# Dilated attention with key rows gathered and transposed per residue, and 32 array columns per head pair at dilation 16

## What was changed

The keys of dilation 4 and 16 are no longer read with a stride. `turned_rows` lists 29 turns: two query tiles, for each residue at dilation 4 two gathers (128 and 64 rows), three tiles for dilation 1, and one gather of 128 rows for each of the 16 residues. SyncE loads each by a strided access of `k_rows`; a turn puts the keys of one residue, contiguous, into a ring of three (`k_t`) or into `k_t1` (dilation 1). Four turns come before the loop and 25 are items, 9 of them in dilation 4 and 16 in dilation 16; with the 48 units there are 73 items. At dilation 16 `q16` holds 32 columns per head pair, and each pair's scores go to their own 32 partitions of the result; the sums take the 32 transposed weights of a pair as stationary and the pair's 128 value columns as moving, so that the result needs no turning back. Half of it belongs to the other head; two VectorE operations keep the right half with a mask of even and odd heads (`even`), and the "back" items are gone. The second chunk of keys at dilation 4 is padded with zeros to 128 rows for the sums.

```diff
+def turned_rows():
+    four = [("K4", r, c) for r in range(4) for c in range(2)]
+    return [("Q", t, 0) for t in range(OWN_TILES)] + four + [("K1", t, 0) for t in range(OWN_TILES + 1)] + \
+        [("K16", r, 0) for r in range(16)]
...
+    if kind == "K4":
+        return io["k_rows"][(TILES - NEAR) * P:].rearrange("(j d) c -> j d c", d=4)[chunk * P:P + chunk * HD, at]
+    return io["k_rows"].rearrange("(j d) c -> j d c", d=16)[:, at]
...
+FIRST_TURNS = 4
...
 def mix_items():
-        items.append(("unit", x))
-        if x.dilation == 4 and x.i >= 3 and far:
-            items.append(("key", far.pop()))
+        if x.dilation == 4:
+            items.append(("unit", x))
+            if x.pair >= 2 and x.r < 3:
+                items.append(("turn", ahead.pop(("K4", x.r + 1, x.pair - 2))))
+            elif x.r == 3 and x.pair:
+                items.append(("turn", ahead.pop(("K1", x.pair - 1, 0))))
+        elif x.dilation == 16:
+            if x.r == 0:
+                items.append(("turn", ahead.pop(("K16", 0, 0))))
+            if x.r < 15:
+                items.append(("turn", ahead.pop(("K16", x.r + 1, 0))))
+            items.append(("unit", x))
...
-        k_t = [sb(f"k_t{two}", [P, 2, SEQ]) for two in range(2)]
+        k_t = sb("k_t", [P, 3, 4, P + OWN // 4])
+        k_t1 = sb("k_t1", [P, 4, (OWN_TILES + 1) * P])
-        q16 = sb("q16", [P, 4, 4, P])
+        q16 = sb("q16", [P, 4, 4, 32])
...
 -                if 4 <= n < TURNS + 4:
+                if n - 4 < FIRST_TURNS:
                     sp.wait_ge(rows_turned, n - 3)
-                elif n >= 4:
-                    sp.wait_ge(score_full, place["key", near - 1 - (n - 4 - TURNS)] + 1)
+                else:
+                    sp.wait_ge(score_full, place["turn", n - 4] + 1)
...
-            for n in range(4, TURNS):
-                load_rows(n)
+            sp.wait_ge(padded, 2)
             for r in (0, 1):
                 load_4(r)
-            load_rows(TURNS)
-            load_rows(TURNS + 1)
+            for n in range(4, 8):
+                load_rows(n)
             sp.dma_start(og[:], io["hg_onorm_g"].broadcast_to([P, HGW])).then_inc(og_landed, 16)
...
-            for n in range(TURNS + 4, TURNS + 6):
+            for n in range(8, 12):
                 load_rows(n)
             load_4(2)
             sp.dma_start(bias1[:], io["bias1"]).then_inc(bias_landed[1], 16)
             sp.dma_start(v1[:], io["v_rows"][(TILES - OWN_TILES - 1) * P:].rearrange("(t p) c -> p t c", p=P)
                          ).then_inc(v1_landed, 16)
-            for n in range(TURNS + 6, OWN_TILES + TILES):
+            load_4(3)
+            for n in range(12, 17):
                 load_rows(n)
-            load_4(3)
...
             for r in range(3, 16):
+                if r + 14 < len(turns):
+                    load_rows(r + 14)
                 load_16(r)
...
 -            pool.memset(q16[:], 0.0).then_inc(q16_cleared, 1)
-                for pair in range(4):
-                    out = q16[:, r % 4, pair, pair * 32:(pair + 1) * 32].rearrange("p (h q) -> p h q", h=2)
...
+                for half in range(2):
+                    x = pool.tensor_tensor(q16[:, r % 4, :, half * 16:(half + 1) * 16], q_t[:, :, r::16],
+                                           half_of[:, half:half + 1].unsqueeze(2).broadcast_to([P, 4, 16]), ALU.mult)
...
 +            dve.memset(v4[HD:P, :, 1], 0.0).then_inc(padded, 1)
+            dve.memset(pt_sb[HD:P, :, 1], 0.0).then_inc(padded, 1)
+            dve.tensor_reduce(even[:, 0:1], ident[:].rearrange("p (b two c) -> p b two c", two=2, c=16)[:, :, 0], AX.XY, ALU.add
+                              ).then_inc(parity_set, 1)
+            dve.wait_ge(parity_set, 1)
+            dve.tensor_scalar(even[:, 1:2], even[:, 0:1], -1.0, 1.0, ALU.mult, ALU.add).then_inc(parity_set, 1)
...
-                        for two in range(2):
-                            last = dve.tensor_copy(k_t[two][:, :, n * P:(n + 1) * P], halves_of(bank)[two])
-                        last.then_inc(score_read, 1)
+                        dve.tensor_copy(turned_into(n), turned_from(bank, n)).then_inc(score_read, 1)
+                        dve.wait_ge(score_read, s + 1)
+                        dve.engine_nop().then_inc(k_t_ready, 1)
...
-                        dve.tensor_copy(o16_t[:, x.r - 3:x.r + 1], o_acc[0:HD, x.group % 2].rearrange(
-                            "p (r c) -> p r c", c=P)).then_inc(sums16_read, 1)
+                        dve.tensor_scalar(o16_even[:], group[:, :, 0:HD], even[:, 0:1], None, ALU.mult).then_inc(even_kept, 1)
+                        dve.wait_ge(even_kept, x.group - 3)
+                        dve.scalar_tensor_tensor(o16[:, x.r - 3:x.r + 1, 0:HD], group[:, :, HD:], even[:, 1:2], o16_even[:],
+                                                 ALU.mult, ALU.add).then_inc(sums16_read, 1)
...
                      for pair in range(4):
-                        mm = pe.matmul(out, q16[:, x.r % 4, pair], k_t[pair // 2][:, pair % 2, x.r::16], start=(pair == 0), stop=(pair == 3))
+                        mm = pe.matmul(out[pair * 32:(pair + 1) * 32], q16[:, x.r % 4, pair], k_t[:, (4 + x.r) % 3, pair, 0:P],
+                                       start=True, stop=True)
...
-                    mm = pe.matmul(out, q4[:, x.r, x.pair], k_t[x.pair // 2][:, x.pair % 2, near * P + x.r::4], start=True, stop=True)
+                    turn_ready(pe, ("K4", x.r, 1))
+                    mm = pe.matmul(out, q4[:, x.r, x.pair], k_t[:, x.r % 3, x.pair], start=True, stop=True)
...
 -                    for h in range(HEADS):
-                        cols = slice(h * 16, (h + 1) * 16)
-                        mm = pe.matmul(bank[0:HD, x.r % 4 * P + h * 16:x.r % 4 * P + (h + 1) * 16],
-                                       v16[:, x.r % 3, h * HD:(h + 1) * HD], pt_sb[:, x.ring, 0, cols], start=True, stop=True)
+                    for pair in range(4):
+                        rows = slice(pair * 32, (pair + 1) * 32)
+                        mm = pe.matmul(bank[rows, x.r % 4 * P:(x.r % 4 + 1) * P], pt_sb[:, x.ring, 0, rows],
+                                       v16[:, x.r % 3, pair * P:(pair + 1) * P], start=True, stop=True)
...
-                    for c, (lo, hi) in enumerate(x.chunks):
-                        v = v4[0:hi - lo, x.r % 2, c, cols] if x.dilation == 4 else v1[:, x.t + c, cols]
-                        mm = pe.matmul(bank[:, cols], pt_sb[0:hi - lo, x.ring, c], v, start=(c == 0),
-                                       stop=(c == len(x.chunks) - 1))
+                    for c in range(2):
+                        v = v4[:, x.r % 2, c, cols] if x.dilation == 4 else v1[:, x.t + c, cols]
+                        mm = pe.matmul(bank[:, cols], pt_sb[:, x.ring, c], v, start=(c == 0), stop=(c == 1))
```

More of the change, by code:

```diff
@@ L377, in _ @@
             for n in range(4):
-                sp.dma_start(places["rows"][:, n], rows_of(io, n)).then_inc(ahead["rows"][n], 16)
+                sp.dma_start(rows_into(places["rows"], n), rows_of(io, n)).then_inc(ahead["rows"][n], 16)
             for s in range(2):
@@ L838, in mix_items @@
 def mix_items():
-    units, far = [Unit(u) for u in range(UNITS)], list(range(TILES - NEAR))
+    turns = turned_rows()
+    ahead = {x: n for n, x in enumerate(turns) if n >= FIRST_TURNS}
     items = []
-    for x in units:
-        if x.dilation == 1 and x.i in (0, 5):
-            items.append(("back", x.i // 5))
-        items.append(("unit", x))
-        if x.dilation == 4 and x.i >= 3 and far:
-            items.append(("key", far.pop()))
-    assert not far
+    for x in [Unit(u) for u in range(UNITS)]:
+        if x.dilation == 4:
[11 more added lines that the diff above has]
+        else:
+            items.append(("unit", x))
+    assert not ahead
     return items
@@ L888, in mix @@
         pt_sb = sb("pt_sb", [P, 4, 2, P])
-        o16_t = sb("o16_t", [HD, 16, P])
+        even = sb("even", [P, 2])
+        o16_even = sb("o16_even", [P, 4, HD])
         o16 = sb("o16", [P, 16, OW])
@@ L998, in group_read, with turn_ready, turned_into, turned_from @@
                 eng.wait_ge(sums_read, g + 1 if g < 4 else g - 3)
-        def halves_of(bank):
-            return [bank[:, two * 2 * P:(two + 1) * 2 * P].rearrange("p (k c) -> p k c", k=2) for two in range(2)]
+        turns = turned_rows()
+        def turn_ready(eng, what):
+            n = turns.index(what)
+            eng.wait_ge(*((k_staged, n - OWN_TILES + 1) if n < FIRST_TURNS else (k_t_ready, n - FIRST_TURNS + 1)))
+        def turned_into(n):
+            kind, at, chunk = turns[n]
+            if kind == "K1":
+                return k_t1[:, :, at * P:(at + 1) * P]
+            return k_t[:, (at if kind == "K4" else 4 + at) % 3, :, chunk * P:P + chunk * HD]
+        def turned_from(bank, n):
+            return bank.rearrange("p (k c) -> p k c", k=4)[:, :, 0:HD if turns[n][2] else P]
         def beside(attention, recurrence):
@@ L1400, in stage_k @@
```

(17 more changed lines are left out.)

56 lines of the change are left out of this document (25 added, 31 removed).

## What the kernel has to compute

```python
DILATED_PATTERNS = ((128, 1), (512, 4), (2048, 16))

def dilated_branch(q, k, v, window, dilation, slopes):
    ...
    qb = split(q)             # positions with equal residue mod d form a subsequence
    kx = with_prev(split(k))
    vx = with_prev(split(v))
    s = jnp.einsum('bdhnqe,bdhnke->bdhnqk', qb, kx) * (1.0 / math.sqrt(E_))
    ...
    s = jnp.where(valid, s + bias, NEG)
    lse = jax.nn.logsumexp(s, axis=-1)
    p = jnp.where(valid, jnp.exp(s - lse[..., None]), 0.0)
    o = jnp.einsum('bdhnqk,bdhnke->bdhnqe', p, vx)
    ...
    return o, lse
```

## Baseline

| what | value |
|---|---|
| median of 3 runs | 986.82 us (981.12 to 1023.36) |
| the profiled execution: time | 986.29 us |
| its span (core 6, the slowest) | 984.5 us |
| its fastest core (core 0) | 959.3 us |
| PE (TensorE) busy | 914.2 us, 93% |
| DVE (VectorE), ACT (ScalarE), POOL (GpSimd) busy | 530.2, 448.6, 71.6 us |

### One profiled run, no edit

How to read it: one execution, slowest core, us unless ns; L and a number is a source line. 1 busy time by engine, 2 the same in 40 slices (tenths; PEclk the granted TensorE clock), 3 DMA queues, 4 the chain that set the end, 5 groups by cost and what they waited for, 6 DMA issues and landing times. The chain is left out here.

```text
span 984.5 us, 12840 instructions; the slowest of 8 cores (959.3 to 984.5 us)
## 1 busy us (share of the span) xinstructions
PE 914.2 (93%) x4756; PEld 774.1 (79%) x4756; DVE 530.2 (54%) x982; ACT 448.6 (46%) x760; POOL 71.6 (7%) x121
## 2 busy tenths in 40 slices
PE   5896999999999999999979899996888989999998
PEld 4685888888788888888767799874667879989896
DVE  5646557547653775475646422327555755555463
ACT  4445356446544754374434332334346335444351
POOL 0000100011001100110023333101000000000000
PEclk9899999999999999999988975667889999999999
DMA  7864265454424453342376212125633244455651
GB/s 233 262 194 161 85 214 175 149 170 162 161 97 162 176 171 103 117 155 97 131 201 227 76 49 65 33 67 191 237 120 136 87 171 168 174 179 194 214 184 43
DMA packets 40156, 147.50 MB, mean 150 GB/s; under 512 B 9504, under 2 KB 9888, under 8 KB 28960
## 3 DMA queue, kind: packets, MB, share of 16 engines
q1 hardware_dynamic: 34048, 135.69, 41.4%
q10 hardware_dynamic: 6048, 11.01, 3.0%
HBM read 133.54 MB, written 13.14 MB: 149 GB/s over the span
## 5 line engine op out<-in xcount | busy, mean ns | idle before, releaser
L762 PE MATMUL ctx_acc<-ctx_w_hi,ctx_a_hi 128*128 128x512 f32 x592 | 235.7, 398 | 21.5 <-DVE ctx_w_lo L595 12.1
L762 PE MATMUL ctx_acc<-ctx_w_lo,ctx_a_hi 128*128 128x512 f32 x592 | 233.4, 394 | 0.0
L762 PE MATMUL ctx_acc<-ctx_w_hi,ctx_a_lo 128*128 128x512 f32 x592 | 233.1, 394 | 0.0
L577 DVE TENSOR_TENSOR ctx_w_lo<-raw,ctx_w_hi 128x2048 fp32r<-128x2048 f32 x44 | 100.8, 2291 | 104.9 <-ACT ctx_w_hi L430 104.9
L762 PEld LDWEIGHTS ctx_acc<-ctx_w_hi,ctx_a_hi 128*128 128x128 f32 x592 | 113.1, 191 | 46.0 <-issue 17.2
L762 PEld LDWEIGHTS ctx_acc<-ctx_w_hi,ctx_a_lo 128*128 128x128 f32 x592 | 113.0, 191 | 24.4
L762 PEld LDWEIGHTS ctx_acc<-ctx_w_lo,ctx_a_hi 128*128 128x128 f32 x592 | 113.1, 191 | 23.4
L1966 DVE TENSOR_TENSOR fin_w_lo<-raw,fin_w_hi 128x2048 fp32r<-128x2048 f32 x42 | 95.2, 2290 | 62.6 <-ACT fin_w_hi L1892 62.6
L1892 ACT ACTIVATE fin_w_hi<-raw 128x2048 fp32r<-128x2048 f32 x42 | 79.0, 1906 | 54.6 <-PE fin_total L2236 38.3
L430 ACT ACTIVATE ctx_w_hi<-raw 128x2048 fp32r<-128x2048 f32 x44 | 84.0, 1908 | 1.7 <-ACT keep_plain_out L518 0.9
L2215 PE MATMUL fin_acc<-fin_a_hi,fin_w_hi 128*128 128x256 f32 x256 | 73.3, 286 | 3.7 <-ACT fin_z L1946 2.3
(11 more groups left out here) (259 smaller groups left out, 1522.1 us busy)
## 6 DMA issues: line engine op xcount, KB each, us to landing
raw<-in_w_in SPq DMA_DIRECT2D x36, 1024.0 KB, 6.0
raw<-in_w_ff SPq DMA_DIRECT2D x32, 1024.0 KB, 5.0
ctx_x_t<-in_x_t SPq DMA_DIRECT2D x16, 512.0 KB, 7.3
keep_y<-in_x_rows SPq DMA_DIRECT2D x16, 512.0 KB, 9.2
raw<-in_w_mkv SPq DMA_DIRECT2D x8, 1024.0 KB, 4.9
mix_v<-v_rows SPq DMA_DIRECT2D x20, 256.0 KB, 2.8
k_rows<-ctx_normed_out ACTq DMA_DIRECT2D x16, 256.0 KB, 2.0
v_rows<-keep_plain_out ACTq DMA_DIRECT2D x16, 256.0 KB, 3.6
```

The lines of the kernel that those rows point to most:

```text
L577: dve.tensor_tensor(w_lo[:, c % 2, half], raw[:, half], w_hi[:, c % 2, half].bitcast(F32), ALU.subtract).then_inc(w_ready[half], 1)
L762: mm = pe.matmul(out, left, right, start=(k == 0 and j == 0), stop=(k == KT - 1 and j == 2))
```

## A guess before measuring

TensorE's queue was taken as the bound. From 986.3 us, the steps +1 - 9 - 7 - 23 - 3 = -41 gave 945.3, on the median 945.5 us, with a range of 930 to 985.

## Measured

New time over old: 0.9705, so faster.

The changed kernel takes 956.97 us in the median of 5 runs (954.05 to 983.06) against 986.82 for the kernel before (981.12 to 1023.36); the ratio is 0.9705, 95% interval 0.9647 to 0.9762. So it is faster by 3.0%. The forecast was 945.5 with a range of 930 to 985: the sign and the range hold, the size was 11.5 us too good. The profiled run took 954.05 us.

The account below looks back on a forecast made before the run.

Parts of the forecast that it names:

- Step A: Entry: two clears and two tiny VectorE operations ahead of staging the queries; +1.0 us, between 0 and +1.8.
- Step B: Dilation 4: contiguous scores, cheaper sums, one turn fewer, no key-row waits; -9 us, between -4 and -12.
- Step C: Dilation 16: turned keys, narrow matmuls, recurrence steps moved in; 52 us, -7, between -12 and +10.
- Rival 3: Dilation 16: weight loads of the narrow matmuls stand bare at full clock; 17 us more, 962; chance 0.10.
- Step D: Dilation 1: units alone at full clock, without turns back or recurrence; 22.9 us left of 45.9, -23.
- Rival 1: Clock stays low from the middle of dilation 16 through dilation 1; 37 us more, 983; chance 0.18.
- Step E: End of the stage: TensorE's idle wait goes because the second chunk is normalised earlier; -3 us, between 0 and -4.

Follow-up runs that it names:

- the wide scores: Changed kernel with dilation 16's queries padded again to 128 columns, four accumulating 128x128 score matmuls over contiguous keys: 950.82 us, ratio 0.9646.
- the strided kernel with the recurrence early: Kernel before with narrow scores and sums on strided keys, no gathers or turns in dilation 16, recurrence at 3 in 4: 946.01 us, ratio 0.9546.
- the strided kernel without turns back, with the recurrence late: Kernel before with narrow scores and sums on strided keys, no "back" items, recurrence still at 1 in 2: 942.46 us, ratio 0.9557.
- half of the stores ahead, at 3 in 7: Changed kernel with three recurrence steps per seven of attention, first eight residues' sums stored while dilation 16 still runs: 949.98 us, ratio 0.9649.
- the gather-ahead run: Changed kernel with the key rows of each residue asked for one residue earlier in SyncE's order: 957.19 us, ratio 0.9704.

## Afterwards

### Why the prediction was right or wrong

That the sum is off by 9 us of 41 only is in good part luck: C gained 9.8 us more than forecast and D 16.3 less, and the two errors partly cancel. Nothing in the forecast tied them, though the quick narrow scores (0.25 us) that shorten C take part in the low clock of D, as the wide scores show.

**Step A** holds: +0.6 where +1.0 stood, though that is less than the cores differ by. The two clears and two small operations take 0.91, 0.48, 0.22 and 0.15 us on VectorE, and the first scores now wait for its staged queries, 7.72 us in the brackets above. With the clears on GpSimd and the two small operations behind the staging the entry was 2.0 us shorter.

**Step B** is 2.5 us short, -6.5 for -9, inside its bounds. Scores and the pair as forecast (2.54 for 2.62); the key-row waits went, but two value waits, 4.9 us together, came, which the step had not counted among what is late next.

**Step C** had the sign, but the size was too small: -7 was forecast and -16.8 measured, beyond the step's bound of -12, which held a pair at 3.0 us where 44.1 / 16 = 2.76 were measured. The mis-sized term is the one of the narrow matmuls, taken at 0.89 for scores and for sums: they took 0.25 and 0.33, near the lower bound of 0.22. I had chosen the nearest row by shape, the recurrence's four in a row, though none of its matmuls has columns to itself. That takes 16 x (0.64 + 0.56) = 19.2 us out of my sum and would leave 49.7 - 19.2 = 30.5 busy; TensorE was busy for 34.1, at a clock of 0.88, and idle for 10.0, mostly waiting for gathered rows (4.6), ScalarE's copies (3.4) and VectorE's (1.0), where I had counted 2. Rival 3, loads standing bare, did not come: a matmul takes 0.06 us with its load. The rule of the Trainium skill (TensorE: Matmul & The Clock Gate, Part 3: Packing small matmuls), that a load runs beside matmuls only when its row group differs, had pointed there; the trace does not agree. The Trainium skill (TensorE: Matmul & The Clock Gate, Why this matters for your kernels) gives 2.38 times for three column tiles of 512 moving columns, which would have been the better guide; here four over strided keys gained 1.83 / 0.59 = 3.1.

**Step D** failed: -23 at full clock was forecast, -6.7 measured. Rival 1's mechanism came true for dilation 1, on six of eight cores, while dilation 16 kept 0.88 to 0.92. The reason I gave for the full clock, that TensorE would be dense before this phase, is what failed. With scores at 0.25 us the engine idles ten of 44 us there and works on narrow columns, and the second chunk of the recurrence, moved ahead as step C says, no longer stands beside dilation 1. The two runs that put full-width matmuls back, on either side of the boundary, had 1.00 on all cores. So it is shown that either lifts the clock here; which of the gathers, the turns, the waits and the narrow columns lets it fall stays open. Without gathers and turns in dilation 16, in the strided kernel with the recurrence early, it still fell on one core of eight.

**Step E** holds at half clock (-2.6 for -3), and for its reason: the strided kernel without turns back, with the recurrence late, kept 13.3. The bound named there, that the store and reload may come later than 12.9 us, became the wait on the two cores at full clock, 16.3 us on core 2, and E was 14.9 and 15.4 there. So in the changed kernel no core had D's and E's gains together. That is no law: with half of the stores ahead, at 3 in 7, all cores had 23.7 or 23.8 and 11.3, and core 0 of the gather-ahead run had 21.5 and 10.9.

**What the parts are worth.** The forecast took the change whole. The narrow columns give the gain of dilation 16; once they overlap, contiguous keys are worth 0.59 - 0.25 = 0.34 us per residue, 5.4 in all, and each needs a turn of 0.55 (575.60 to 576.15), 8.8 in all, and a load that lands just in time.

### What to carry to other kernels

When a matmul is cut into column groups, price it near one group's time, and then ask again what is worth doing beside it: of 1.83 us of strided reads a turn of 0.55 saves 1.83 - 0.99 = 0.84, of 0.59 it saves 0.34. Where a stage gets thinner, look at the granted clock of the stage behind it; here wide matmuls on either side of the boundary kept it at 1.00. When a stage gets shorter, a chain of store and reload that ran beside it can become the end.

### What the runs showed of the hardware that I had not expected

- Four fp32 matmuls of 32 stationary columns, each with its own load and its own 32 partitions of the result, take 0.25 us at full clock from the first start to that of the next work (576.15 to 576.40), against 0.99 for four of 128 columns; with keys at a stride of 16 elements 0.59 against 1.83.
- The strided scores took 0.59 us at full and at half clock alike, as the wide ones had taken 1.83 and 1.85, while the contiguous narrow ones go from 0.25 to 0.43 (567.15 to 567.58). The Trainium skill (SBUF — State Buffer, Door 1: The DMA port swizzle) says that each access which crosses into a new line of 16 bytes pays; the trace agrees, with about twice the time at a stride of four (0.66 for 0.33 in dilation 4) and at 16 (1.83 for 0.99).
- One kernel's cores differ in the clock of dilation 1 by about a factor of two with the same instructions: 0.50 to 0.55 on six, 1.00 on two, 36.3 to 37.8 against 21.5 us.
